# The Conformer output projection in high and low parts, the recurrence in pairs of chunks, and the squares added on VectorE

### Which function is being tuned?

```python
hm = rmsnorm(x, g_mix) * (1.0 + sc1) + sh1
proj = hm @ w_in + b_in
u_lru, gate_lru, conf_a, conf_b, bg_lru, bg_conf = jnp.split(proj, SPLITS, axis=-1)
xc, new_lru_buf = causal_dwconv(u_lru, lru_buf, lru_conv_w, lru_conv_b)      # 4 taps
hseq, h_last = rg_lru(xc, h0, start, lru_wa, lru_ba, lru_wx, lru_bx, lru_lambda)
out_a = (hseq * jax.nn.gelu(gate_lru)) @ w_lru_o
glu = conf_a * jax.nn.sigmoid(conf_b)
dc, new_conf_buf = causal_dwconv(glu, conf_buf, conf_conv_w, conf_conv_b)    # 31 taps
out_b = jax.nn.silu(layernorm(dc, conf_ln_g, conf_ln_b)) @ w_conf_o
merged = jax.nn.sigmoid(bg_lru) * out_a + jax.nn.sigmoid(bg_conf) * out_b
x = x + gt1 * (merged @ w_out)
x = x + gt2 * moe(rmsnorm(x, g_ffn) * (1.0 + sc2) + sh2, ...)

# in rg_lru: r, i are sigmoids of block-diagonal products of xc
log_a = -LRU_C * r * jax.nn.softplus(-lam)
a, mult = jnp.exp(log_a), jnp.sqrt(-jnp.expm1(2.0 * log_a))
h[t] = a[t] * h[t - 1] + mult[t] * i[t] * xc[t]
```

### What does the change do?

The pieces of "co" are split like all others, and its input `dc` gets a high part from ScalarE and a low part from VectorE (`dc_hi`, `dc_lo`, in memory that later holds the parts of `z`). VectorE adds the eight rows of squares, so "var" is one matmul per half. The recurrence runs in four rounds of two chunks with buffers of half the size, and its products stand elsewhere in `work`; VectorE's convolution steps for chunks 2 and 3 stand between its low-part subtractions. GpSimd splits piece 16 earlier, VectorE piece 17, GpSimd those after it.

```diff
     for n, (kind, g, c) in enumerate(stream):
-        if kind in ("in", "lo"):
-            split_no[n] = len(split_at)
-            split_at.append(n)
+        split_no[n] = len(split_at)
+        split_at.append(n)
...
-        tt = carve(region_b, 4352, (GC, T))
-        ii = carve(region_b, 4352 + GC * T, (GC, T))
-        rec = carve(region_b, 4352 + 2 * GC * T, (GC, T))
+        tt = carve(region_b, 4352 + 2 * GC * T, (2, T))
+        ii = carve(region_b, 4352 + 3 * GC * T - 2 * T, (2, T))
+        dc_hi, dc_lo = z_lo, z_hi
         x1 = carve(region_b, 4352, (NT, D))
...
-        last_u = carve(region_d, 7616, (D,))
+        rec = carve(region_d, 6528, (2, T))
+        xc_flat = [region_d[:, 4352 + 2 * h * T:4352 + 2 * (h + 1) * T] for h in range(2)]
+        ii_flat, rec_flat = region_b[:, 4352 + 3 * GC * T - 2 * T:4352 + 3 * GC * T], region_d[:, 6528:6528 + 2 * T]
+        last_u = carve(region_d, 5376, (D,))
         hf = carve(region_d, 0, (2, D))
         hft = carve(region_d, 2 * D, (2, KC, P))
         xg = [region_d[:, 0:D], region_d[:, D:2 * D], region_e[:, 0:D]]
...
...
             for m in range(GC):
                 work += [("in", g, m)]
-                if (h, w, m) == (0, "co", 1):
+                if (h, w, m) == (0, "co", 2):
                     work += [("var", 0, 0)]
                     work += [(x, 0, c) for c in range(2) for x in ("r", "i")]
-                if (h, w, m) == (0, "co", 2):
-                    work += [(x, 0, c) for c in range(2, GC) for x in ("r", "i")]
-                if (h, w) == (1, "co") and m >= 2:
-                    work += [(x, 1, c) for c in range(2 * m - 4, 2 * m - 2) for x in ("r", "i")]
+                if (h, w, m) == (1, "co", 2):
+                    work += [(x, 1, c) for c in range(2) for x in ("r", "i")]
             for m in range(GC):
                 work += [(w, h, m)]
+                if (h, w, m) in ((0, "co", GC - 1), (1, "co", 0)):
+                    work += [(x, h, c) for c in range(2, GC) for x in ("r", "i")]
         by_act = [w[0] not in ("co", "lo") for w in work]
         place = {w: n for n, w in enumerate(work)}
 
...
...
         split_after = {}
         for q in range(2, len(split_at)):
-            at = max([last_use(split_at[q - 2])] + [last_use(m) for m in range(split_at[q] - 1) if m not in split_no])
-            split_after.setdefault(at, []).append(q)
+            split_after.setdefault(last_use(split_at[q - 2]), []).append(q)
...
             split_lo(15)
             products(7)
             add_block(6)
+            split_lo(16)
             add_block(KC - 1)
-            for q in range(16, len(split_at)):
+            pool.wait_ge(xc_ok, 2)
+            for q in range(18, len(split_at)):
                 split_lo(q)
 
...
 
                     act.wait_ge(last_tr, 1)
-                    ins = s_.activation(two(tt[:, m, :]), pair(n), ACT.Sigmoid, bias=rt[:, k, R_BA:R_BA + 1])
+                    if k % 2 == 0 and k:
+                        act.wait_ge(z_ok, k // 2)
+                    ins = s_.activation(two(tt[:, m % 2, :]), pair(n), ACT.Sigmoid, bias=rt[:, k, R_BA:R_BA + 1])
                 elif kind == "i":
                     k = g * GC + m
-                    ins = s_.activation(two(ii[:, m, :]), pair(n), ACT.Sigmoid, bias=rt[:, k, R_BX:R_BX + 1])
+                    ins = s_.activation(two(ii[:, m % 2, :]), pair(n), ACT.Sigmoid, bias=rt[:, k, R_BX:R_BX + 1])
                 elif kind == "mean":
...
-            def decay(g):
+            def decay(p):
 
                 act.wait_ge(sp_ok, 1)
-                if g:
-                    act.wait_ge(z_ok, g)
-                for c in range(GC):
-                    s_.activation(rec[:, c, :], tt[:, c, :], ACT.Exp, scale=sp8n[:, g * GC + c:g * GC + c + 1])
-                for c in range(GC):
-                    ins = s_.activation(tt[:, c, :], tt[:, c, :], ACT.Tanh, scale=sp4[:, g * GC + c:g * GC + c + 1])
+                act.wait_ge(pair_act, sum(by_act[:place[("i", p // 2, 2 * (p % 2) + 1)] + 1]))
+                for c in range(2):
+                    s_.activation(rec[:, c, :], tt[:, c, :], ACT.Exp, scale=sp8n[:, 2 * p + c:2 * p + c + 1])
+                for c in range(2):
+                    ins = s_.activation(tt[:, c, :], tt[:, c, :], ACT.Tanh, scale=sp4[:, 2 * p + c:2 * p + c + 1])
                 ins.then_inc(t_ok, 1)
-                act.wait_ge(fall_ok, g + 1)
+                act.wait_ge(fall_ok, p + 1)
                 s_.activation(tt, tt, ACT.Sqrt).then_inc(sqrt_ok, 1)
-                s_.activation(xc, xc, ACT.Identity, bias=ones[:, 0:1], scale=-1.0).then_inc(decay_ok, 1)
+                xp = xc[:, 2 * (p % 2):2 * (p % 2) + 2, :]
+                s_.activation(xp, xp, ACT.Identity, bias=ones[:, 0:1], scale=-1.0).then_inc(decay_ok, 1)
 
...
                 if (kind, g, m) == ("in", G_BC, 3):
 
-                    for k in range(KC):
-                        act.wait_ge(ln_ok, k + 1)
-                        s_.activation(dc[:, k, :], dc[:, k, :], ACT.Silu, bias=rt[:, k, R_LNB:R_LNB + 1],
-                                      scale=rt[:, k, R_LNG:R_LNG + 1]).then_inc(sn_ok, 1)
+                    for k in range(KC + 1):
+                        if k < KC:
+                            act.wait_ge(ln_ok, k + 1)
+                            s_.activation(dc[:, k, :], dc[:, k, :], ACT.Silu, bias=rt[:, k, R_LNB:R_LNB + 1],
+                                          scale=rt[:, k, R_LNG:R_LNG + 1]).then_inc(sn_ok, 1)
+                        if k:
+                            act.wait_ge(sn_ok, k)
+                            s_.activation(dc_hi[:, k - 1, :], dc[:, k - 1, :], ACT.Copy).then_inc(dc_hi_ok, 1)
...
-                if (kind, g, m) in (("in", G_BC, GC - 1), ("i", 1, GC - 1)):
-                    act.wait_ge(pair_act, sum(by_act[:n + 1]))
-                    decay(int(kind == "i"))
+                if (kind, g, m) == ("in", G_BC, 3):
+                    decay(0)
+                if kind == "i" and m % 2 and (g, m) != (0, 1):
+                    decay(2 * g + m // 2)
...
                 for k in range(KC):
                     if x_hi is z_hi and k % GC == 0:
                         pe.wait_ge(z_lo_ok, k // GC + 1)
+                    if x_hi is dc_hi:
+                        pe.wait_ge(dc_lo_ok, k + 1)
                     for w, xs in ((w_hi, (x_hi, x_lo)), (w_lo, (x_hi,))):
...
                     else:
-                        ins = chunk(n, raw[f % 2], m % 2, dc)
+                        ins = chunk_split(n, split_no[f], m % 2, dc_hi, dc_lo)
...
-                    for k in range(KC):
-                        pe.wait_ge(sq_ok, k + 1)
-                        for h in range(2):
-                            ins = mm(ps[:, bank(n) + h, 0:HALF], ones[:, :], ln_sq[:, k, h * HALF:(h + 1) * HALF],
-                                     start=(k == 0), stop=(k == KC - 1))
+                    pe.wait_ge(sq_summed, 1)
+                    for h in range(2):
+                        ins = mm(ps[:, bank(n) + h, 0:HALF], ones[:, :], ln_sq[:, 0, h * HALF:(h + 1) * HALF],
+                                 start=True, stop=True)
...
+            def lru_bias(k):
                 m = k % GC
...
+            def lru_tap(k, j):
+                acc, acs = xc[:, k % GC, 0:TP], seqs(xc[:, k % GC, TP:])
+                w = rt[:, k, R_LW + j:R_LW + j + 1]
+                ch.wait()
+                ch.do(v.scalar_tensor_tensor(acc, u[:, k, j:j + TP], w, acc, ALU.mult, ALU.add))
+                ins = v.scalar_tensor_tensor(acs, u_s[:, k, :, j:j + TS], w, acs, ALU.mult, ALU.add)
+                if j < 3:
+                    ch.do(ins)
+                else:
+                    ins.then_inc(xc_ok, 1)
+
...
+            def w_low(q):
+
+                dve.wait_ge(w_lo_ok, q)
+                dve.wait_ge(w_hi_ok, q + 1)
+                v.tensor_tensor(w_lo[:, q % 2], raw[split_at[q] % 2], w_hi[:, q % 2].bitcast(F32), ALU.subtract)\
+                 .then_inc(w_lo_ok, 1)
 
             n = place[("mean", 0, 0)]
             dve.wait_ge(pair_act, sum(by_act[:n + 1]))
...
                 v.tensor_tensor(dc[:, hs], dc[:, hs], ln_mean.unsqueeze(1).to_broadcast([P, GC, T]), ALU.subtract)\
                  .then_inc(cent_ok, 1)
             last_rows(0, 62, 0)
+            w_low(17)
+            dve.wait_ge(sq_ok, KC)
+            ch.link(v.tensor_tensor(ln_sq[:, 0:4], ln_sq[:, 0:4], ln_sq[:, 4:8], ALU.add))
+            ch.link(v.tensor_tensor(ln_sq[:, 0:2], ln_sq[:, 0:2], ln_sq[:, 2:4], ALU.add))
+            v.tensor_tensor(ln_sq[:, 0], ln_sq[:, 0], ln_sq[:, 1], ALU.add).then_inc(sq_summed, 1)
             dve.wait_ge(mod_store, 16 * 8)
-            for k in range(GC):
+            for k in range(2):
                 lru_conv(k)
 
             n = place[("var", 0, 0)]
...
             ch.link(v.reciprocal(ln_rstd, ln_rstd))
             for k in range(KC):
```

(127 more changed lines are left out.)

### What did one profiled run look like?

One profiled execution on the slowest core, in us unless ns is written; L12 is line 12 of the kernel. 1 busy time (PEld: TensorE's weight loads), 2 busy tenths in 40 slices (PEclk: granted clock), 3 DMA queues, 4 the chain that ended last, 5 costly groups with the idle time before them and its releaser, 6 DMA issues.

```text
span 924.4 us, 13286 instructions
## 1 busy us (share of the span) xinstructions
PE 867.7 (94%) x5473; PEld 730.4 (79%) x5473; DVE 674.2 (73%) x920; ACT 432.3 (47%) x398; POOL 311.2 (34%) x181
## 2 busy tenths in 40 slices
PE   3899999998989999999999996899998999999996
PEld 3798888898978888899994456778886887787873
DVE  2429999999887494931122558789898989889867
ACT  5443232324246725341210133367767768767855
POOL 5344655745440050243310323102332335431105
PEclk9999999999999999999999996999999999999999
DMA  9988677422120140162546105489999999999962
GB/s 319 340 238 277 231 259 259 142 71 92 46 91 1 46 138 1 46 198 72 186 150 262 45 24 211 154 299 340 361 339 351 362 353 355 347 354 361 358 229 97
DMA packets 76394, 194.20 MB, mean 210 GB/s; under 512 B 7879, under 2 KB 48967, under 8 KB 65949
## 3 DMA queue, kind: packets, MB, share of 16 engines
q1 hardware_dynamic: 71245, 182.19, 55.6%
q0 software_dynamic: 4944, 10.78, 4.3%
q10 hardware_dynamic: 144, 0.38, 0.1%
HBM read 185.41 MB, written 15.95 MB: 218 GB/s over the span
## 4 chain that ended last, share of the span: by engine, by line
PE 40%; DVE 33%; DMA 15%; ACT 6%; issue 2%; POOL 2%; SPq 2%; DVEq 0%; ACTq 0%; POOLq 0%
PE ps L1324 19%; DVE ps L1737 13%; DMA ring_a<-in_w_up 9%; DVE slot_c L1896 8%; PE ps L1412 6%; PE ps L1312 5%; DVE slot_a L1896 3%; DMA ring_a<-in_w_gate 3%; ACT slot_c L1095 2%; POOL w_lo L765 2%; PE ps L1506 2%; SPq L545 2%; PE ps L1356 2%; DMA region_b<-in_w_ada 1%; DVE region_b L2032 1%
## 5 line engine op out<-in xcount | busy, mean ns | idle before, releaser
L765 POOL TENSOR_TENSOR w_lo<-ring_a,w_hi 128x2048 fp32r<-128x2048 f32 x28 | 136.3, 4870 | 240.7 <-ACT w_hi L955 240.7
L1896 DVE TENSOR_TENSOR slot_c<-ring_a,slot_c 128x2048 fp32r<-128x2048 f32 x72 | 164.0, 2287 | 20.1 <-ACT slot_c L1095 19.8
L1324 PE MATMUL ps<-hm_hi,w_hi 128*128 128x272 f32 x720 | 152.2, 293 | 7.4 <-POOL w_lo L765 3.1
L1095 ACT ACTIVATE slot_c<-ring_a 128x2048 fp32r<-128x2048 f32 x72 | 137.4, 1916 | 45.6 <-DMA ring_a<-in_w_gate 26.9
L1324 PE MATMUL ps<-hm_lo,w_hi 128*128 128x272 f32 x720 | 149.4, 289 | 0.0
L1324 PE MATMUL ps<-hm_hi,w_lo 128*128 128x272 f32 x720 | 149.3, 290 | 0.0
L1737 DVE SCALAR_TENSOR_TENSOR ps<-region_b,rt,ps 128x512 f32<-128x512 f32 x208 | 137.6, 744 | 0.0
L1324 PEld LDWEIGHTS ps<-hm_hi,w_hi 128*128 128x128 f32 x720 | 112.8, 190 | 23.1 <-issue 18.1
L1506 PE MATMUL ps<-slot_c,xgt_hi 128*128 128x512 f32 x384 | 126.2, 399 | 1.5 <-DVE slot_c L1896 1.3
L1324 PEld LDWEIGHTS ps<-hm_lo,w_hi 128*128 128x128 f32 x720 | 113.8, 190 | 0.0
L1324 PEld LDWEIGHTS ps<-hm_hi,w_lo 128*128 128x128 f32 x720 | 113.6, 191 | 0.0
(11 more groups left out here) (348 smaller groups left out, 1444.7 us busy)
## 6 DMA issues: line engine op xcount, KB each, us to landing
ring_a<-in_w_gate SPq DMA_DIRECT2D x32, 1024.0 KB, 8.1
ring_a<-in_w_up SPq DMA_DIRECT2D x32, 1024.0 KB, 8.4
ring_a<-in_w_down SPq DMA_DIRECT2D x32, 1024.0 KB, 7.2
ring_a<-in_w_in SPq DMA_DIRECT2D x24, 1024.0 KB, 6.5
region_c<-in_w_ada SPq DMA_DIRECT2D x20, 1024.0 KB, 5.7
ring_a<-in_w_conf_o SPq DMA_DIRECT2D x4, 1024.0 KB, 5.8
ring_a<-in_w_lru_o SPq DMA_DIRECT2D x4, 1024.0 KB, 5.2
region_d<-in_w_ada SPq DMA_DIRECT2D x3, 1024.0 KB, 13.0
```

The costliest lines, as they stand in the source:

```text
L765: g.tensor_tensor(w_lo[:, q % 2], raw[split_at[q] % 2], w_hi[:, q % 2].bitcast(F32), ALU.subtract)\
L1095: s_.activation(hi_slot(n), raw_slot(n), ACT.Copy).then_inc(unit_hi, 1)
L1324: ins = mm(ps[:, bank(n) + h, 0:HALF], w[:, q % 2, k, m * P:(m + 1) * P], x[:, k, h * HALF:(h + 1) * HALF], start=(k == 0 and w is w_hi an ...
L1896: v.tensor_tensor(lo_slot(n), raw_slot(n), hi_slot(n).bitcast(F32), ALU.subtract).then_inc(unit_lo, 1)
```

### How fast was the old version?

| What | Value |
|---|---|
| Time, median of 3 runs | 926.54 us (924.21 to 926.83) |
| Profiled execution, its own time | 926.18 us |
| Span of the profile | 924.4 us |
| PE (TensorE) busy | 867.7 us, 94% |
| DVE (VectorE) busy | 674.2 us, 73% |
| ACT (ScalarE) busy | 432.3 us, 47% |
| POOL (GpSimd) busy | 311.2 us, 34% |
| Chain that ended last, by engine | PE 40%, DVE 33%, DMA 15%, ACT 6% |

### What did the forecast say?

TensorE was taken to set the pace where the change acts. Its gain of 18.5 us, less 7 for the split input, 3 for the pairs and 1 for GpSimd, leaves 7.5 us saved: 919 us, between 910 and 926.

### Did it help?

Change in run time: +0.84%.

The change makes the kernel slower: 933.87 us (median of 20 runs, 928.03 to 940.03) against 926.11 us for the kernel before (20 runs), a ratio of 1.0084 with a 95% interval of 1.0067 to 1.0101. That is 7.8 us more, where 7.5 us less was forecast. The profiled execution has a span of 936.0 us; its own time was 938.0 us, 4.1 us above the median.

A forecast was written before the change was run, and what follows sets the result against it.

The forecast's parts named there:

- What TensorE saves: Conformer projection stage: eight split projection chunks save about 10 us, the variance sum 6.5 us; 18.5 us with an earlier start.
- The earlier start behind the mean: First branch-gate weight, split before the mean: its chunk starts some 2 us earlier.
- The wait for the split input: First projection chunk: eight rows from VectorE take 13 us against 6 us of TensorE work, a wait of 7 us.
- The pairs: Recurrence in pairs of chunks: short waits for buffers and ScalarE's function changes, estimated at 3 us.
- GpSimd's subtractions: Three further weight splits on GpSimd can slow VectorE; 1 us allowed.
- The other side that the prediction named: Shorter recurrence rounds hold TensorE some 6 us more at each of three further pairs: about 937 us; chance of slower 0.09.

### Why was the prediction wrong?

The main cause of the loss is the low-part subtraction on GpSimd. While GpSimd subtracted a weight piece of 128x2048 (4.5 to 5.2 us), a VectorE instruction with two inputs in SBUF (the on-chip memory in which the tiles lie), or a small copy inside it, stood still until GpSimd was done: six times in the touched stage, about 25 us in all, with a copy of 0.2 us that took 4.3 us. With GpSimd's subtraction cut to 8 of 256 columns for the pieces of this stage the changed kernel took 918.48 us instead of 933.87 us, 15.4 us less; the same cut gave the kernel before only 3.0 us (921.89 against 924.93 us). The difference, 12.4 us, is more than the whole loss of 7.8 us. In the profiles 8.5 us of it lie ahead of the output product w_out, which starts at 497.00 us after the change and at 483.48 us with the cut, and at 490.90 and 485.84 us in the kernel before; where the other 4 us arise no run shows. Without the holds the changed kernel comes out ahead, 918.48 against 921.89 us, though the intervals of the two ratios (0.9858 to 0.9941 and 0.9934 to 0.9992) just touch. With the low parts of six pieces made by VectorE itself, 2.3 us each, the changed kernel took 927.12 us, 6.7 us less. TensorE never waited for GpSimd in this stage of the changed kernel, so the loss reached it through VectorE.

Point by point:

- **What TensorE saves: right.** The forecast was 10 us from eight projection chunks in high and low parts (6.07 us for a chunk against 7.34 us) and 6.5 us from the variance sum. After the change the variance sum took 1.08 us in place of 7.62, and three projection chunks in a row took 18.24 us, 6.08 us each, in the run with the subtraction cut. The earlier start behind the mean came too: TensorE waited 1.70 us there for the low part before, and not at all after.
- **The wait for the split input: right in kind, somewhat less.** Forecast were 7 us, since VectorE needs 1.65 us for each of eight rows while TensorE needs 0.75. Rows came every 1.46 us; the first projection chunk took 10.8 us instead of 6 us in the run with the cut (begun at 288.27 us, its last row at 298.37 us, and 0.75 us for that), a cost of 4.8 us.
- **The pairs: too small.** Three microseconds were set down for short waits at the pairs, without a chain worked out for a single round. Even with GpSimd's subtraction cut TensorE lost about 8.4 us there: 1.1 us at the first pair's products (5.3 us, where the kernel before takes 4.2), 2.6 at the second's (6.6 us for products that ran in 4.0 at the third pair), 3.3 at the fourth's (7.3 us), and about 1.4 us in chunks behind these waits that ran partly at a lower clock.
- **GpSimd's subtractions: the step that failed.** They were given 1 us, as three further splits that "can slow VectorE". The row quoted for it, a mean subtraction of 9.39 us for two instructions, was itself one such hold: the same two instructions take 4.76 us with GpSimd idle, so 4.6 us for a single split. So the price of one hold stood in the rows, and the sum gave three of them 1 us together. And the count was wrong: what matters is not how many splits are added but how many of all splits now fall on a chain that TensorE waits for. Before, VectorE was busy or held for 92.6 of 130 us in this stage (255 to 385 us), with waits for ScalarE of up to 13.5 us in which holds could vanish: four instructions were held for about 16 us (the last just behind that window), and GpSimd's subtraction cost 3.0 us of time, mostly as TensorE's own waits for low parts. After, VectorE was busy or held for 112.6 us, its rounds gate the next pair's buffers, and six holds fell on those rounds and the convolution steps that feed them.

The sum, corrected with what was measured: 16.6 us of matmul work saved in the stage (10.1 by the eight chunks, 6.5 by the variance sum); 4.8 us lost to the split input and 8.4 us to the pairs, which leaves 3.4 us. Between the two kernels with GpSimd's subtraction cut 3.4 us were measured, and 3.2 us in the stage alone (129.5 against 132.7 us). The subtractions then cost 12.4 us more than before. 3.4 less 12.4 is a loss of 9.0 us, against 7.8 us in the first measurement. That is no second check, since the 9.0 us are the same medians taken apart another way, with the kernel before at 924.93 us in the later session and 926.11 us in the first. The other side that the prediction named, recurrence rounds whose own length holds TensorE some 6 us more at each of three pairs, and a time of about 937 us, is close in time, but not for its reason: the rounds alone explain about 8 us, and with GpSimd's subtraction cut the changed kernel was no slower than the one before.

What stays open is how the 8 us of the pairs divide between ScalarE's function changes and the reuse of buffers: no run took these apart. Nor was a kernel tried with whole rounds of four chunks beside the split projection, as the parts of `dc` now lie where the larger buffers lay.

### What carries over to other kernels?

Work that moves to GpSimd, or stays there, was not free for VectorE here: price it as one hold of GpSimd's whole instruction length on whatever VectorE instruction of the held kinds (listed below) meets it, and count the holds on the chain that the bounding engine waits for, not those that were added. When a profile shows a short instruction with two very different lengths, look at GpSimd's timeline at that moment before calling the long one its cost. And before cutting a loop into more rounds, write out one round from the last producer to the release of its buffer, since that length, and not the sum of the work, is what the next round waits for.

### What did the runs show of the hardware?

In these traces a GpSimd subtraction with two inputs in SBUF and some VectorE instructions excluded each other until the one that began first was done. Held were VectorE's additions and subtractions of tensors and its convolution steps with two SBUF inputs (0.19 us became 4.60 us, 0.75 us became 5.11 us), and plain copies of 128x32 and 128x66 elements from SBUF to SBUF (0.2 us became 3.89 to 4.48 us). In the other direction a scan of VectorE held a GpSimd subtraction of 128x64 elements, which took 4.18 us instead of 0.32 us. Not held were VectorE's long convolution, which takes one input from PSUM, the memory that the matmuls write (26 steps took 17.20 us, 0.66 us each, with subtractions of GpSimd at 211.38 and 221.23 us in the same stretch; 17 steps with GpSimd idle for most of them took 11.28 us, also 0.66 us each), and the reciprocal with its single input, which took 3.55 us with a GpSimd subtraction begun 0.16 us after it and 3.55 us without one. This agrees with the Trainium skill, page "SBUF — State Buffer", section "Who interferes with whom": VectorE's second read port is the one that GpSimd uses, whoever comes first keeps it for its whole instruction, and an instruction of VectorE with at most one SBUF input outside its two-port modes does not contend. The copies fit what that section says of two-port modes, which a copy can enter and in which it contends as well.

The second surprise is the price of a wait of TensorE beyond the wait. After standing still for 6.7 us it ran the next three recurrence products in 2.0 to 2.2 us each, in place of 1.08 to 1.18 us, at a granted clock of 0.50 from 370 to 376 us, the lower of the two levels (1.2 and 2.4 GHz); before the wait, from 350 to 362 us, it was 1.00.
